# A hybrid diffusion layer on 8 cores: modulation by column blocks, and attention that begins with two chunks of keys

## The chip, the cores and the metric

The kernel runs on the 8 NeuronCores of one Trainium2 chip. Each core computes one of the 8 batch elements by itself, with the same program and no exchange between the cores. The metric is the device time of one execution on the slowest of the eight, in microseconds (us).

## What is computed

One layer, for one batch element per core: 2048 latent tokens of width 1024 and 256 context tokens. Cut to what matters here:

```python
shift_x, scale_x, gate_x = split(silu(c) @ w_ada + b_ada, 3)     # adaLN, w_ada is 1024 x 3072
shift_c, scale_c, gate_c = split(silu(c_ctx) @ w_ada + b_ada, 3)
hx = x * (1 + scale_x) + shift_x                                 # latent tokens
hc = ctx * (1 + scale_c) + shift_c                               # context tokens
px, pc = split(hx @ w_in), split(hc @ w_in)
# compressed keys/values (128 wide), rotary key (32 wide), compressed queries (256 wide)
kn, v = rms_norm(ckv) @ w_ukv        # 8 heads, 64 + 64 wide, context and latent tokens
kr = rope(kr_x), kr_c                # one rotary key for all heads
qn, qr = rms_norm(cq) @ w_uq         # latent tokens only, qr is rotated too
att = softmax((qn @ kn.T + qr @ kr.T) * 96**-0.5) @ v            # 2048 queries, 2304 keys
y_conv = (silu(gc) * bc * conv3(cc * xc)) @ w_out_conv
y_mla = (silu(gm) * att) @ w_out_mla
merged = (sigmoid(g_conv) * y_conv + sigmoid(g_mla) * y_mla) @ w_o
out = layer_norm(2**0.25 * x + gate_x * merged) * ln_g + ln_b
```

## The kernel before

Five engines run lists of instructions written out by hand; semaphores join them. TensorE (PE) multiplies, ScalarE (ACT) does squares, exponentials and part of the copies out of PSUM, VectorE (DVE) the rest of these, GpSimd (POOL) modulates the latent tokens and casts weights, and SyncE (SP) issues every DMA, in one queue.

**The start** (`sync_0`, `gpsimd_0`, `scalar_0`, `tensor_0`, `vector_0`). The 2048 latent columns are four chunks n = 0 to 3 of 512; key chunk ci = 0 is the context, ci = n + 1 is latent chunk n. SP loads two thirds of w_ada in eight row blocks `wa` of 1 MiB (L383), four blocks `wbf` of the input projection (0 compressed keys and values, 1 rotary key, 2 and 3 compressed queries), the context, and x in halves of a chunk (`xst`, L399). A row block adds to all 2048 columns of shift and scale (L574), so these exist only after the last block: DVE copies them out (L700), PE turns them (L580), DVE adds the bias (L703). Then DVE and POOL modulate (L710, L717, L463) and PE compresses chunk by chunk (L602): all four blocks for ci = 1 and 2, only blocks 0 and 1 for ci = 3 and 4. Each chunk then goes through squares (L506), sums over partitions (L628, L634), logarithm and exponential for the root (L516, L519), the norm (L725, L730), the products for keys, values and queries (L644, L651, L661) and their copies out (keys L736 on DVE and L525 on ACT, values L530, queries L755). These products share a ring of four PSUM banks, in the order of the list `UPS`. POOL adds the rotary terms (L471) and a DMA spreads them over the heads (L412).

**The attention loop** (`scalar_1`, `tensor_1`, `vector_1`). A quad is four heads by one chunk of queries; 8 quads by 18 key tiles of 128 give 144 slots. In a slot k, PE computes two times two heads of scores (L857, eight matmuls each time), ACT exponentiates each pair (L816, `pt<-pb`), and PE adds the denominators and the two halves of the values (L875, twelve matmuls). Between the two scores of a slot PE does a piece of other work, a fill: `FILL_ORDER` names the units, `PASSES` how many passes of four matmuls with 512 columns each unit has, and a unit takes two passes a slot (three if it carries ":3"). "k30" is the product for keys of latent chunk 3, head pair 0; "v", "q", "cq" are values, queries and compressed queries, "sq" their sum of squares; "xc", "cc", "bc" are conv branch products of 8 passes. All fills share one PSUM bank: the next unit begins when DVE (for sq, ACT) has read the last one. `SQUARE_AT`, `NORM_AT`, `CONV_AT`, `ATTEND_AT` and `GATE_AT` say behind which slot DVE does its other work. Fills have 284 passes in 142 slots: 126 slots with 2, 8 with 3, 8 with 1; two slots have none.

**Behind the loop** (from L1067 on) stand the remaining projections, the gates, the output product and the layer norm. The change leaves their code as it is, but for the counts waited for.

## Time and profile before

| | us |
|---|---|
| median of 3 runs | 723.42 |
| lowest and highest of the 3 | 721.76, 803.79 |
| span of the profiled execution, slowest core | 719.6 |
| spans of the other cores | 717.5 to 719.3 |
| PE busy | 665.7 (93%) |
| ACT busy | 418.3 (58%) |
| DVE busy | 341.7 (47%) |
| POOL busy | 151.2 (21%) |

The span runs from the first to the last instruction on a core. PE busy is the union of its matmuls with modelled ends, PEld that of its weight loads, which overlap them. A row of the timeline gives start and duration in us, the engine and line of the kernel, what it writes and reads, how many instructions are merged in the row, and in brackets the idle time before it and what ended that. PEclk is the granted TensorE clock as a share of 2.4 GHz.

### The profile page before, as it was taken

Reading aid. Unit: us, or ns where it says so; the run is one execution under the profiler, and the core shown is the slowest. Engines: PE = TensorE matmul, PEld = TensorE weight load, DVE = VectorE, ACT = ScalarE, POOL = GpSimd, SP = SyncE. Lnnn points to the kernel's source line nnn. Section 1 sums busy time; section 2 is a strip of 40 time slices with the busy share of each in tenths; the row PEclk is TensorE's granted clock in tenths of the full one; section 3 lists DMA queues with packets and bytes.
Section 4 is the critical chain, followed back from the end, with each engine's and each line's share of the span. In section 5 each row is a group of like instructions: output and inputs, shape, how many; then the busy total and the mean of one; then the engine's idle time right before and its main releaser. Section 6 shows DMA issues by size and latency. Waiting matters only on the chain.

```text
span 719.6 us, 17778 instructions; the slowest of 8 cores (717.5 to 719.6 us)
## 1 busy us (share of the span) xinstructions
PE 665.7 (93%) x6846; PEld 303.8 (42%) x6879; DVE 341.7 (47%) x445; ACT 418.3 (58%) x504; POOL 151.2 (21%) x121
## 2 busy tenths in 40 slices
PE   3557879999999999999999999999999999999993
PEld 0123334545444444554444444444444444444441
DVE  0044534445436422426333656535345755655667
ACT  1037589999999999999997224333221321222224
POOL 1027410000002000000100434418202232232235
PEclk9989999999999999999999999999999999999997
DMA  8999940222111200000201576724601212212223
GB/s 237 337 324 328 247 108 3 61 90 61 42 36 40 83 2 3 3 2 3 82 10 31 177 245 196 258 90 138 184 3 59 88 61 87 87 60 88 68 80 146
DMA packets 21299, 76.42 MB, mean 106 GB/s; under 512 B 2401, under 2 KB 4961, under 8 KB 19042
## 3 DMA queue, kind: packets, MB, share of 16 engines
q1 hardware_dynamic: 21218, 75.28, 33.5%
q8 instruction: 58, 0.95, 0.6%
q14 instruction: 23, 0.19, 0.1%
HBM read 64.52 MB, written 8.39 MB: 101 GB/s over the span
## 4 chain that ended last, share of the span: by engine, by line
PE 84%; DMA 6%; ACT 3%; DVE 2%; issue 2%; SPq 2%; POOL 1%; DVEq 0%; ACTq 0%; POOLq 0%
PE pb L857 17%; PE pb L1315 15%; PE pb L1067 13%; PE pb L875 12%; PE pb L1324 8%; PE pb L1348 7%; DMA xst<-x_t 6%; PE pb L914 5%; ACT pt L816 2%; PE pb L602 2%; PE pb L910 1%; PE pb L907 1%; SPq L383 1%; POOL hxT L463 1%; SPq L295 1%
## 5 line engine op out<-in xcount | busy, mean ns | idle before, releaser
L816 ACT ACTIVATE pt<-pb 128x1024 bf16<-128x1024 f32 x288 | 281.1, 1022 | 10.0 <-PE pb L857 3.3
L857 PE MATMUL pb<-qT,kT 128*32 128x512 bf16 x2304 | 179.0, 380 | 3.9 <-ACT pt L816 1.8
L1315 PE MATMUL pb<-hxT,wgt 128*128 128x512 bf16 x501 | 115.0, 379 | 0.6
L1067 PE MATMUL pb<-hxT,wbf 128*128 128x512 bf16 x439 | 96.2, 379 | 0.6 <-issue 0.2
L875 PE MATMUL pb<-pt,vals 128*32 128x512 bf16 x1152 | 90.5, 379 | 0.0
L857 PEld LDWEIGHTS pb<-qT,kT 128*32 128x32 bf16 x2304 | 52.4, 94 | 81.9 <-issue 76.6
L1275 ACT ACTIVATE sgc<-pb 128x512 f32<-128x512 f32 x32 | 19.1, 597 | 105.0 <-PE pb L1315 100.4
L1315 PEld LDWEIGHTS pb<-hxT,wgt 128*128 128x128 bf16 x512 | 50.1, 98 | 60.4
L306 POOL CAST wbf<-wst 128x1024 bf16<-128x1024 f32 x11 | 11.6, 1081 | 280.6 <-PE pb L914 147.0
L1067 PEld LDWEIGHTS pb<-hxT,wbf 128*128 128x128 bf16 x448 | 43.8, 98 | 53.0 <-issue 0.4
L914 PE MATMUL pb<-hxT,wbf 128*32 128x512 bf16 x768 | 58.8, 379 | 0.0
L875 PE MATMUL pb<-pt,ones_bf 128*32 128x512 bf16 x576 | 58.4, 379 | 0.0
L1348 PE MATMUL pb<-wo_bf,merged 128*128 128x512 bf16 x250 | 56.7, 379 | 0.3
L1383 DVE TENSOR_TENSOR sgc<-pb,sgc 128x512 f32<-128x512 f32 x32 | 22.1, 692 | 55.3 <-PE pb L1324 55.3
L875 PEld LDWEIGHTS pb<-pt,vals 128*32 128x32 bf16 x1152 | 35.2, 97 | 28.2 <-issue 2.8
L304 ACT CAST wbf<-wst 128x1024 bf16<-128x1024 f32 x13 | 13.6, 1044 | 56.3 <-DMA wst<-w_blk 33.6
L1251 POOL TENSOR_TENSOR mv<-mv,consts 128x1 f32<-128x1 f32 x12 | 17.5, 1456 | 127.3 <-DVE mv L1410 127.3
L1275 ACT ACTIVATE sgl<-pb 128x512 f32<-128x512 f32 x32 | 19.1, 597 | 34.8 <-PE pb L1315 34.7
L1120 ACT ACTIVATE sgm<-pb 128x512 f32<-128x512 f32 x32 | 19.1, 597 | 32.9 <-PE pb L1067 31.7
L1348 PEld LDWEIGHTS pb<-wo_bf,merged 128*128 128x128 bf16 x256 | 25.1, 98 | 30.2
L1253 POOL TENSOR_TENSOR rr<-rr,lnb 128x1024 f32<-128x1024 f32 x12 | 32.0, 2665 | 17.3 <-ACT rr L1263 17.3
L602 PE MATMUL pb<-hxT,wbf 128*128 128x512 bf16 x95 | 25.0, 412 | 10.0 <-DVE ckvn L725 6.3
(140 smaller groups left out, 715.9 us busy)
## 6 DMA issues: line engine op xcount, KB each, us to landing
wst<-w_blk SPq DMA_DIRECT2D x40, 512.0 KB, 5.1
wa<-w_ada SPq DMA_DIRECT2D x8, 1024.0 KB, 17.0
xst<-x_t SPq DMA_DIRECT2D x8, 1024.0 KB, 12.9
out<-rr SPq DMA_DIRECT2D x15, 512.0 KB, 2.6
wst<-x SPq DMA_DIRECT2D x12, 512.0 KB, 3.7
wst<-w_ada SPq DMA_DIRECT2D x8, 512.0 KB, 4.2
wst<-w_o SPq DMA_DIRECT2D x8, 512.0 KB, 4.4
kT<-krot SPq DMA_DIRECT2D x8, 256.0 KB, 8.3
```

Of the source, the lines that this page charges most:

```text
L602: ins = pe.matmul(px_bank(ci, what)[:, :W], lhsT=wbf[what][:, kc * 128:(kc + 1) * 128], rhs=rhs, start=(kc == 0), stop=(kc == 7))
L816: act.activation(out=pt[i % 4][:], in_=Sps[(i + 1) % 2][:], func=AF.Exp, scale=SM_SCALE).then_inc(s_exp, 1)
L857: ins = pe.matmul(Sps[(i + 1) % 2][m:m + 32, j * 512:(j + 1) * 512], lhsT=kT[:, h0 + j, kt * 128 + m:kt * 128 + m + 32], rhs=qT[:, qc % 2, ...
L875: ins = pe.matmul(out[32 * h:32 * h + 32, :], lhsT=lhsT, rhs=pt[(2 * k + h // 2) % 4][:, (h % 2) * 512:(h % 2 + 1) * 512], start=(kt == 0) ...
L914: ins = pe.matmul(fill_ps[m:m + 32, :], lhsT=w[:, c * 128 + m:c * 128 + m + 32], rhs=hxT[:, c, b * 512:(b + 1) * 512], start=(c == 0), sto ...
L1067: ins = pe.matmul(out, lhsT=wbf[k % 5][:, kc * 128:(kc + 1) * 128], rhs=hxT[:, kc, n * 512:(n + 1) * 512], start=(kc == 0), stop=(kc == 7))
L1253: pool.tensor_tensor(out=rr[s][:], in0=rr[s][:], in1=lnb[:], op=ALU.add).then_inc(s_yp, 1)
L1275: act.activation(out=dst[m % 2][:], in_=gbank(m, t), func=AF.Sigmoid).then_inc(s_sig, 1)
L1315: ins = pe.matmul(gbank(m, t), lhsT=wgt[:, 2 * i + t, kc * 128:(kc + 1) * 128], rhs=hxT[:, kc, n * 512:(n + 1) * 512], start=(kc == 0), st ...
L1324: ins = pe.matmul(gbank(m, t), lhsT=wb[:, j, i * 128:(i + 1) * 128], rhs=src[:, j, n * 512:(n + 1) * 512], start=(j == 0), stop=(j == 3))
L1348: ins = pe.matmul(wbank(m, hf), lhsT=merged[n % 2][:, kc, (m % 4) * 128:(m % 4 + 1) * 128], rhs=wo_bf[:, kc, hf * 512:(hf + 1) * 512], sta ...
L1383: dve.tensor_tensor(out=gate[s][:], in0=gbank(m, t), in1=gate[s][:], op=ALU.mult).then_inc(s_mrg, 1)
```

## The change

**Modulation by column blocks.** w_ada's columns for shift and scale are laid out on the host in eight blocks: block kc holds the 128 shift and 128 scale columns of hidden columns kc, for all 1024 rows. With each goes a transfer `front` of 640 KiB: the same hidden columns of latent chunk 0, of the four first weight blocks and of the context. SP issues them in turn. PE computes a block's shift and scale (L603, eight fp32 matmuls in four column groups), compresses the block before it (L621 context, L627 chunk 0, all four projection blocks), and turns and sums the groups (L612, two matmuls of two columns). DVE copies, adds the bias and modulates chunk 0; POOL modulates the context; ACT casts the weights, which stay in `wfirst`. The scaling of w_ukv and w_uq moves from ACT to POOL.

**Fewer keys at the start.** The start prepares key chunks ci = 0, 1 and 2 only, and compresses ci = 2 in one pass over kc (L640). Latent chunks 2 and 3 have their keys compressed, rotated, normed and multiplied out within the loop (units ckv, kr, sk, k, v). x comes in quarters of a chunk (512 KiB, `xq`).

**The loop.** Quads 0 and 1 are cut in two key parts: slots 0 to 9 and 10 to 19 take key tiles 0 to 9 of quads 0 and 1, slots 20 to 27 and 28 to 35 the other eight tiles; the first parts' sums wait in `half` (L1089) and are added in L1093. The fills have 326 passes in 141 slots: 54 slots with 3, 65 with 2, 4 with 4, 18 with 1; three slots have none. The tables for DVE follow.

The diff, cut to its core:

```diff
-
-FILL_ORDER = """cq20 k30 k31 k32 k33 v30 v31 v32 v33 xc00 q10 cq21 q11 cc00 sq20 xc01 q12 q13 cc01:3 xc02 q14 cc02 q15
-q16 q17 xc03 cc03 cq30 q20 q21 cq31 q22 q23 bc00 sq30 q24 bc01 q25 xc10 q26 q27 cc10 xc11:3 q30 q31 cc11:3 q32 q33 xc12:3
-q34 q35 cc12 xc13 q36 q37 cc13 bc02 bc03 bc10 bc11 bc12 bc13""".split()
...
+SEGS = [(0, 0, 10), (1, 0, 10), (0, 10, 18), (1, 10, 18)] + [(quad, 0, 18) for quad in range(2, NQUAD)]
+KSTEP = [(quad, kt, seg) for seg, (quad, a, b) in enumerate(SEGS) for kt in range(a, b)]
+SEG_OF = {quad: seg for seg, (quad, a, b) in enumerate(SEGS) if b == 18}
+
+
+FILL_ORDER = """ckv20:3 kr20:4 sk20 ckv30:3 kr30:4 sk30 k20 k21 k22 k23 v20 v21 k30 v22 k31 k32 k33 v23 v30 v31 v32 v33
+q10 q11 q12 q13 cq20:3 xc00:3 cq21:3 q14 cc00:3 sq20 xc01:3 q15 q16 q17 cc01:3 xc02:3 q20 q21 cc02:3 q22 q23 xc03:3 cc03:3
+cq30:3 q24 q25 cq31:3 q26 q27 bc00:3 sq30 bc01:3 xc10:3 q30 q31 cc10:3 q32 q33 xc11:3 cc11:3 q34 q35 xc12:3 cc12:3 q36 q37
+xc13:3 cc13:3 bc02:3 bc03:3 bc10:3 bc11:2 bc12:2 bc13:2""".split()
...
+SQUARE_AT = {2: ("ckv", 2, 0), 8: ("ckv", 3, 0), 36: ("cq", 2, 0), 40: ("cq", 2, 1), 73: ("cq", 3, 0), 78: ("cq", 3, 1)}
+KNORM_AT = {7: 2, 13: 3}
+NORM_AT = {48: 2, 87: 3}
+CONV_AT = {70: ((0, 0),), 76: ((0, 1),), 81: ((0, 2),), 119: ((1, 0),), 120: ((1, 1),), 123: ((1, 2),)}
+ATTEND_AT = {28: (0, 0, 1), 30: (0, 1, 2), 32: (0, 2, 4), 37: (1, 0, 1), 38: (1, 1, 2), 42: (1, 2, 4), 55: (2, 0, 1),
+             56: (2, 1, 2), 60: (2, 2, 4), 77: (3, 0, 1), 82: (3, 1, 2), 84: (3, 2, 4), 93: (4, 0, 1), 94: (4, 1, 2),
+             98: (4, 2, 4), 109: (5, 0, 1), 110: (5, 1, 2), 114: (5, 2, 4), 126: (6, 0, 1), 127: (6, 1, 2),
+             129: (6, 2, 4)}
+GATE_AT = {42: (0,), 44: (1, 2), 45: (3,), 46: (4,), 52: (5, 6), 54: (7,), 60: (8,)}
...
+STREAM = [("u", 0), ("u", 1), ("u", 2), ("w", 4), ("w", 5)]
...
+UPS = [("sk", 0, 0), ("sk", 1, 0), ("sq", 1, 0)]
+UPS += [("k", _p, c) for _p in range(2) for c in range(4)] + [("v", 0, kt) for kt in range(2)]
+UPS += [("q", 1, h) for h in range(4)] + [("v", 1, kt) for kt in range(2, 6)] + [("q", 1, h) for h in range(4, 8)]
+UPS += [("sk", 2, 0), ("sq", 2, 0)] + [("k", 2, c) for c in range(4)] + [("v", 2, kt) for kt in range(6, 10)]
...
-            sp.dma_start(out=wa[kc][:], in_=wada_d[kc * 128:(kc + 1) * 128, 0:2048]).then_inc(s_wa[kc], 16)
+            sp.dma_start(out=wa[kc][:].rearrange("p k f -> p (k f)"), in_=wada_d[kc]).then_inc(s_wa[kc], 16)
+            sp.dma_start(out=fr[kc][:], in_=front_d[kc]).then_inc(s_fr[kc], 16)
...
+        front_used(2)
         stream_dma(0)
+        tabk_dma(0)
...
-        sp.dma_start(out=xst[0][:].rearrange("p k t -> p (k t)"),
-                     in_=ctxT_d.rearrange("p k t -> p (k t)")).then_inc(s_xst[0], 16)
         stream_dma(2)
-
...
+        tabq_dma(0)
+        for q in range(4):
+            x_dma(1, q)
         tabk_dma(1)
...
         x_dma(2, 0)
         x_dma(2, 1)
+        krot_dma(0)
+        krot_dma(1)
+        x_dma(2, 2)
+        x_dma(2, 3)
         tabk_dma(2)
         x_dma(3, 0)
         x_dma(3, 1)
+        krot_dma(2)
+        x_dma(3, 2)
+        x_dma(3, 3)
...
+        def modulate_context(kc):
+            shift, scale = hx_cols(kc, 1)
+            pool.wait_ge(s_fr[kc], 16)
+            pool.wait_ge(s_mod, kc + 1)
+            pool.tensor_scalar(out=hcT[:, kc, :], in0=fr[kc][:, 1024:1280], scalar1=scale, scalar2=shift, op0=ALU.mult,
+                               op1=ALU.add).then_inc(s_hxc, 1)
...
+        for kc in range(8):
+            modulate_context(kc)
+        scale_up(0)
+        pool.wait_ge(s_wcp, 1)
+        rotary(1)
+        scale_up(1)
+        scale_up(2)
+        for kc in range(8):
+            modulate(1, kc)
+        for kc in range(8):
+            modulate(2, kc)
+        pool.wait_ge(s_hxp, 16)
+        rotary(2)
+        for kc in range(8):
+            modulate(3, kc)
+        pool.wait_ge(s_hxp, 24)
+        rotary(3)
+        w_cast(4)
+        pool.wait_ge(s_wcp, 4)
         rotary(4)
...
+            act.copy(out=wfirst[:, :, kc * 128:(kc + 1) * 128],
+                     in_=fr[kc][:, 512:1024].rearrange("p (b f) -> p b f", b=4)).then_inc(s_wf, 1)
...
+        def mod_product(kc):
+            if kc == 0:
...
             pe.wait_ge(s_wa[kc], 16)
-            for j in range(4):
-                ins = pe.matmul(bank(7)[32 * j:32 * j + 32, :], lhsT=cs[:, kc, :], rhs=wa[kc][:, j * 512:(j + 1) * 512],
+            for k in range(8):
+                j = 32 * (k % 4)
+                ins = pe.matmul(bank(6)[j:j + 32, 0:256], lhsT=cs[:, k, :], rhs=wa[kc][:, k, :], start=(k < 4),
+                                stop=(k >= 4))
+            ins.then_inc(s_modmm, 1)
+
+        def mod_turn(kc):
+            pe.wait_ge(s_modcp, kc + 1)
...
+            for t in range(2):
+                ins = pe.matmul(bank(7)[:, 4 * kc + 2 * t:4 * kc + 2 * t + 2], lhsT=modrow[kc % 2][:, t * 128:(t + 1) * 128],
+                                rhs=pick_sb, start=True, stop=True)
+            ins.then_inc(s_modtp, 1)
+
+        def first_compressed(kc):
+
+            pe.wait_ge(s_wf, kc + 1)
+            pe.wait_ge(s_hxc, kc + 1)
...
+                ins = pe.matmul(px_bank(0, what)[:, :NCTX], lhsT=wfirst[:, what, kc * 128:(kc + 1) * 128], rhs=hcT[:, kc, :],
                                 start=(kc == 0), stop=(kc == 7))
...
+                    ins.then_inc(s_px, 1)
+            pe.wait_ge(s_hxd, kc + 1)
+            for what in range(4):
+                ins = pe.matmul(px_bank(1, what), lhsT=wfirst[:, what, kc * 128:(kc + 1) * 128], rhs=hxT[:, kc, 0:512],
...
+                if kc == 7:
+                    ins.then_inc(s_px, 1)
...
+        def compressed():
+
+            pe.wait_ge(s_ckvn, 2)
+            pe.wait_ge(s_t12, 2)
+            pe.wait_ge(s_cqn, 2)
...
+                pe.wait_ge(s_hxp, kc + 1)
+                for what in range(4):
+                    ins = pe.matmul(px_bank(2, what), lhsT=wfirst[:, what, kc * 128:(kc + 1) * 128],
+                                    rhs=hxT[:, kc, 512:1024], start=(kc == 0), stop=(kc == 7))
+                    if kc == 7:
+                        ins.then_inc(s_px, 1)
...
+        for kc in range(8):
+            mod_product(kc)
+            if kc:
+                first_compressed(kc - 1)
+            mod_turn(kc)
+        first_compressed(7)
         sum_keys(0)
-        compressed(1, 0)
+        sum_keys(1)
+        sum_queries(1)
         keys(0)
-        compressed(1, 1)
-        sum_keys(1)
+        keys(1)
         values(0)
-        compressed(1, 2)
...
+        queries(range(4))
+        values(1)
+        queries(range(4, 8))
+        compressed()
+        sum_keys(2)
+        sum_queries(2)
+        keys(2)
+        values(2)
...
         dve.wait_ge(s_px, 2)
         dve.tensor_copy(out=krot[0][64:128, 0:NCTX], in_=px_bank(0, 1)[64:128, 0:NCTX]).then_inc(s_krc, 1)
+        rotary_terms(1)
         norm_keys(0)
+        norm_keys(1)
         odd_keys(0)
-        rotary_terms(1)
-        norm_keys(1)
-        for ci in range(2, 4):
-            odd_keys(ci - 1)
-            rotary_terms(ci)
-            norm_queries(ci - 1)
-            norm_keys(ci)
-            if ci == 2:
-                queries(range(4))
-        odd_keys(3)
-        rotary_terms(4)
-        queries(range(4, 8))
-        norm_keys(4)
+        norm_queries(1)
+        odd_keys(1)
+        queries(range(8))
+        rotary_terms(2)
+        norm_keys(2)
+        norm_queries(2)
+        odd_keys(2)
+        values(2)
 
...
+            quad, kt, seg = KSTEP[k]
...
-                pe.wait_ge(s_ckvn, 5)
-                pe.wait_ge(s_t12, 8)
+                pe.wait_ge(s_cqn, 4)
             else:
                 pe.wait_ge(s_exp, i - 1)
-            if quad == 0 and p == 0 and kt in (6, 10, 14):
-                pe.wait_ge(s_krl[(kt + 2) // 4], 32)
-                if kt == 14:
-                    pe.wait_ge(*fill_used(("k", 3, 3)))
...
+                if last < 18:
+                    if seg == 0 and part == 0:
+                        dve.wait_ge(s_hxp, 24)
+                    dve.tensor_copy(out=half[quad][part][:], in_=src).then_inc(s_acc, 1)
+                elif first:
+                    if part == 0:
+                        dve.wait_ge(s_acc, 3 * quad + 3)
+                    dve.tensor_tensor(out=dst[:], in0=src, in1=half[quad][part][:], op=ALU.add).then_inc(s_acc, 1)
+                else:
+                    dve.tensor_copy(out=dst[:], in_=src).then_inc(s_acc, 1)
```

PE at the start of the program, before. `wa` is a block of w_ada, `t` the buffer for the turn, `hcT` and `hxT` the modulated context and latent tokens, `ckvn` the normed keys:

```order
L574 MATMUL pb<-wa_73,cs 32x512 x4
L580 MATMUL pb<-ident,t_75 128x128 x4
L602 MATMUL pb<-hcT,wbf_55 128x256 x8
L602 MATMUL pb<-hcT,wbf_56 128x256 x8
L628 MATMUL pb<-sqk,ones_bf 128x256
L602 MATMUL pb<-hxT,wbf_55 128x512 x8
L644 MATMUL pb<-ckvn_87,wukv_bf 128x256 x4
L602 MATMUL pb<-hxT,wbf_56 128x512 x8
```

The same engine and place after the change, from the last block of w_ada on:

```order
L603 MATMUL pb<-wa_73,cs 32x256 x8
L621 MATMUL pb<-hcT,wfirst 128x256 x2
L627 MATMUL pb<-hxT,wfirst 128x512 x4
L612 MATMUL pb<-small_sb,t_84 128x2 x2
L621 MATMUL pb<-hcT,wfirst 128x256 x2
L627 MATMUL pb<-hxT,wfirst 128x512 x4
L662 MATMUL pb<-sqc,ones_bf 128x256
L662 MATMUL pb<-sqk,ones_bf 128x512
L669 MATMUL pb<-sqq,ones_bf 128x512
```

Behind the last block of w_ada there now stand two groups of six compressing matmuls in place of the whole compression of context and chunk 0.

DVE behind the modulation of chunk 0, before. `krot` is the rotary key, `t` its terms, `kT` the keys (L736, on 64 partitions), `qT` the queries:

```order
L759 CAST krot_83<-pb 64x256
L725 TENSOR_TENSOR ckvn_87<-pb,rsk 128x256
L736 CAST kT<-pb 64x256 x4
L745 TENSOR_TENSOR t_75<-pb,tabk 64x512
L747 TENSOR_TENSOR t_76<-pb,tabk 64x512
L725 TENSOR_TENSOR ckvn_88<-pb,rsk 128x512
L736 CAST kT<-pb 64x512 x4
```

The same engine and place after the change, as far as the values of ci = 2, the last DVE work before the loop:

```order
L787 CAST krot_97<-pb 64x256
L768 TENSOR_TENSOR t_84<-pb,tabk 64x512
L770 TENSOR_TENSOR t_85<-pb,tabk 64x512
L746 TENSOR_TENSOR ckvn_101<-pb,rsc 128x256
L746 TENSOR_TENSOR ckvn_102<-pb,rsk 128x512
L759 CAST kT<-pb 64x256 x4
L752 TENSOR_TENSOR cqn<-pb,rsq 128x512 x2
L759 CAST kT<-pb 64x512 x4
L778 TENSOR_TENSOR qT<-pb,tabq_108 128x512 x8
...
L784 CAST vals<-pb 128x512 x4
```

All eight queries now stand in one row, ahead of everything of ci = 2.

PE in one slot of the loop, slot 4, before: scores, one pass for keys of chunk 3, scores, and the sums:

```order
L857 MATMUL pb<-qT,kT 32x512 x8
L898 MATMUL pb<-ckvn_87,wukv_bf 32x512 x4
L857 MATMUL pb<-qT,kT 32x512 x8
L875 MATMUL pb<-pt_867,ones_bf 32x512 x2
L875 MATMUL pb<-pt_868,ones_bf 32x512 x2
```

The same engine and slot after the change, with the last passes of the rotary key product of chunk 2:

```order
L894 MATMUL pb<-qT,kT 32x512 x8
L956 MATMUL pb<-hxT,wfirst 32x512 x16
L894 MATMUL pb<-qT,kT 32x512 x8
L917 MATMUL pb<-pt_872,ones_bf 32x512 x2
L917 MATMUL pb<-pt_873,ones_bf 32x512 x2
```

Between the two scores of slot 4 there stand 16 matmuls where there were four.

## Rows read from the trace of the kernel before

**Rows 1.** Page, part 4: the chain that ended last, by engine.

```profile
PE 84%; DMA 6%; ACT 3%; DVE 2%; issue 2%; SPq 2%; POOL 1%; DVEq 0%; ACTq 0%; POOLq 0%
```

**Rows 2.** Windows: stretch, length, busy time by engine, PEclk, DMA share, GB/s.

```profile
0.00:30.00 30.00, 13.15 (x56) 1.62 (x56) 0.17 (x1) 2.78 (x3) 3.15 (x15) 1.00 0.89 277
30.00:45.00 15.00, 7.97 (x33) 3.03 (x29) 4.94 (x12) 4.40 (x6) 1.94 (x2) 1.00 0.99 331
45.00:60.00 15.00, 10.67 (x43) 4.90 (x44) 5.76 (x11) 8.08 (x14) 6.47 (x9) 0.77 1.01 322
75.00:90.00 15.00, 12.31 (x48) 5.00 (x48) 8.42 (x14) 9.86 (x19) 5.21 (x7) 0.89 1.06 248
46.00:49.00 3.00, 0.00 (x0) 0.08 (x1) 2.23 (x4) 0.00 (x0) 1.95 (x2) 0.59 1.01 336
60.00:66.00 6.00, 4.01 (x17) 1.57 (x17) 2.52 (x4) 4.25 (x8) 3.59 (x6) 1.00 1.00 329
80.00:83.00 3.00, 1.49 (x7) 0.39 (x4) 2.45 (x4) 2.61 (x6) 1.93 (x3) 1.00 1.11 230
95.47:390.20 294.73, 290.29 (x5164) 139.30 (x5158) 117.52 (x137) 283.67 (x294) 9.60 (x9) 1.00 0.14 39
```

**Rows 3.** Timeline of the start: w_ada's last block, its turn, modulation.

```profile
32.15 1.94 PE L574 MATMUL pb<-wa,cs 128*32 128x512 f32 x8 [1.76 <-DMA wa<-w_ada]
35.05 1.08 PE L580 MATMUL pb<-ident,t 128*128 128x128 f32 x4 [0.96 <-DVE t L700]
...
42.92 1.39 DVE L717 TENSOR_SCALAR hxT<-xst,mod 128x512 bf16<-128x512 f32 x2 [2.28 <-DMA xst<-x_t]
...
58.50 3.02 POOL L463 TENSOR_SCALAR hxT<-xst,mod 128x512 bf16<-128x512 f32 x4 [1.20 <-DMA xst<-x_t]
```

**Rows 4.** Timeline of the start: one chunk's steps from compression to queries.

```profile
52.84 1.45 DVE L736 CAST kT<-pb 64x256 bf16<-64x256 f32 x4 [4.14 <-PE pb L644]
...
71.77 2.48 DVE L755 TENSOR_TENSOR qT<-pb,tabq 128x512 bf16<-128x512 f32 x4 [1.38 <-PE pb L661]
...
76.51 0.60 ACT L506 ACTIVATE sqk<-pb 128x512 bf16<-128x512 f32 x1 [1.13 <-PE pb L602]
76.74 2.52 DVE L736 CAST kT<-pb 64x512 bf16<-64x512 f32 x4 [2.48 <-PE pb L644]
...
78.36 1.89 PE L602 MATMUL pb<-hxT,wbf 128*128 128x512 bf16 x8
...
80.61 0.69 ACT L516 ACTIVATE rsk<-pb,consts 128x512 f32<-128x512 f32 x1 [0.29 <-PE pb L628]
...
81.39 0.63 ACT L519 ACTIVATE rsk<-rsk 128x512 f32<-128x512 f32 x1
...
81.93 1.29 DVE L730 TENSOR_TENSOR cqn<-pb,rsq 128x512 bf16<-128x512 f32 x2
...
92.63 2.38 ACT L530 CAST vals<-pb 128x512 bf16<-128x512 f32 x4 [1.21 <-PE pb L651]
...
92.76 0.38 PE L651 MATMUL pb<-wukv_bf,ckvn 128*128 128x512 bf16 x1 [0.22 <-DVE qT L755]
```

**Rows 5.** Timeline of the loop: exponentials (ACT L816) of slot 0 on, and two long runs.

```profile
95.47 8.90 ACT L816 ACTIVATE pt<-pb 128x1024 bf16<-128x1024 f32 x9 [0.46 <-PE pb L857]
...
149.40 2.97 ACT L816 ACTIVATE pt<-pb 128x1024 bf16<-128x1024 f32 x3
...
154.26 20.14 ACT L816 ACTIVATE pt<-pb 128x1024 bf16<-128x1024 f32 x20
...
320.13 35.74 ACT L816 ACTIVATE pt<-pb 128x1024 bf16<-128x1024 f32 x36 [0.18 <-PE pb L857]
```

**Rows 6.** Timeline of PE in slot 94, a slot with three passes, to slot 95.

```profile
288.72 0.62 PE L857 MATMUL pb<-qT,kT 128*32 128x512 bf16 x8
289.15 0.83 PE L914 MATMUL pb<-hxT,wbf 128*32 128x512 bf16 x12
...
290.87 0.62 PE L857 MATMUL pb<-qT,kT 128*32 128x512 bf16 x8
```

## What the change was predicted to do

> **What bounds the kernel now.** I read the chain that ended last first: the span hangs on PE for 84% and on DMA for 6% [rows 1]. The windows tell where: in the first 60 us the DMA share is 0.89 to 1.01 while PE is busy for less than three quarters, and in the loop, from the first exponential at 95.5 us to 390.2 us, PE is busy for 290.3 of 294.7 us at full clock and ACT for 283.7 [rows 2]. So the start is bound by the load, then by a chain through ACT and DVE, and the loop by PE and ACT together. An exponential follows the last after 0.99 us (36 in 35.74 us), so a slot with two passes takes 1.99 us [rows 5]; a slot with three takes 2.15 us, from 288.72 to 290.87 us, and there PE alone sets the pace [rows 6]. Behind the loop the work is the same before and after, so two terms remain: when the first exponential starts, and how long 144 slots take.
>
> **The start, first part: the load.** Before, the last block of w_ada has landed at 32.1 us [rows 3]. By then 8.31 MB (0 to 30 us at 277 GB/s) and 0.70 MB more had moved [rows 2], against 8.43 MB asked for so far: some 0.6 MB of later transfers run along. After, w_ada and front are 8.39 + 5.24 MB, with the 0.04 MB of small 13.67 MB, so 14.27 MB must move. 13.28 MB have moved by 45 us, and then it goes at 322 GB/s [rows 2]: front 7 lands at 48.1 us. Up to latent chunk 1 there follow w_ukv, w_uq, two tables and x, 4.19 MB more: 18.46 MB, at 61.1 us. POOL modulates its last two pieces by 62.7 us (3.02 us for four [rows 3]).
>
> Per block, 5.2 us of load stand against PE's 1.94 us for shift and scale [rows 3], 1.1 us for six compressing matmuls (0.22 each with 512 columns, from 1.89 us for eight [rows 4]) and under 0.5 us for the turn (half of L580's 1.08 us [rows 3]): 3.5 us, hidden by the load. Behind the last landing: PE ends block 6 (1.1), turns (0.4), DVE adds (0.2) and modulates (0.7, half of 1.39 [rows 3]), PE compresses (1.1), and handovers take 0.4: context and chunk 0 are compressed at 52.0 us.
>
> **The start, second part: the chain to the first scores.** Durations are those of [rows 4] throughout. ACT squares four times (0.6 each, less for the context: 2.2), then logarithm and exponential for the context's keys (1.3): 55.5. DVE norms (0.4); ACT's next root is out at 56.8, the norm of ci = 1 at 57.6. Then DVE is the chain, since all this is queued on it in order: odd keys of the context 1.45, two query norms 1.29, odd keys of ci = 1 2.52, four queries 2.48, which ends at 65.4. ACT reads values meanwhile. The ring of four banks adds one turn: the last value product waits for the fourth query's bank, ACT reads it, and only then goes the last query product: 0.2 + 0.5 + 0.6 + 0.4 (a product starts 0.22 us after the bank is free and the copy follows), 67.1. In PE's queue the compression of ci = 2 stands behind it, although its input was there at 62.7. It takes 32 matmuls, 7.1 us: 74.2. PE has little to do from 52 to 67 us. A stretch in which it idled had a clock of 0.59, one with 4.0 of 6 us busy kept 1.00 [rows 2]; in 45 to 60 us the mean was 0.77. I add 1.0 us, halfway between no loss and 1.9 us for some 4 us at 1.2 GHz: 75.2.
>
> Then the same chain once more: three squares 1.8, root 1.3, norm 0.7, query norms 1.29 (the second root is out 0.6 later and lies between), odd keys 2.52, the last value product 0.4: scores at 83.9, first exponential at 84.6 us, 10.9 us earlier than 95.5 [rows 5]. Rotary keys and their DMAs, POOL's scaling and casts, and the wait of sums for four value copies on DVE (2.8 us, behind three scores and an exponential) lie beside this; the last may cost 0.5 us.
>
> **The loop.** The passes go from 284 to 326: 42 more, for compressed and rotary keys (32), sums (2), keys and values (8) of two chunks or one. At 0.21 us a pass (twelve matmuls take 0.83 us, eight 0.62 [rows 6]) they would cost 8.8 us on a PE without a gap. By slots: 46 more with three passes, each 0.17 longer than 1.99 (7.8 us); four with four, each 0.17 and another 0.21 longer (1.5 us); two more pairs of logarithm and exponential on ACT. Such a pair lengthens four exponentials from 3.97 to 4.86 us (from 149.40 to 154.26 [rows 5]), 0.9 each: 1.8 us. Slots with one pass gain nothing, as ACT takes its 1.99 us. DVE: a value product of one slot is now read in the same slot at five places, which the sums wait for (0.7 for the copy, of which scores cover 0.4; 0.2 to 0.3 each), and the copies behind the first part of quad 1 (three of 0.7) meet those of keys: 0 to 2.0 us, I take 1.2, near the middle, since convolutions and reciprocals are spread thinner than before, which gains something too. Sum: 12.3 us.
>
> At one place the Trainium skill would have it otherwise. PE is busy for 290.3 of 294.7 us, but its weight loads for only 139.3 [rows 2]. Its page "Perfetto Trace Analysis" (Identifying the Most-Contended Engine) says that matmul busy share is not a good measure of headroom and weight load share is; by that the added passes find room, and the 9.3 us of longer slots fall away. The 2.15 us of a slot with three passes speak against it, so I take the rows.
>
> **Sum.** 719.6 - 10.9 + 12.3 = 721.0 us of span. The runs' median lies 3.8 us above the span of the profiled execution, so 724.8 us.
>
> **Rivals.**
> - *The passes hide.* The loop grows by 3.0 us only: 715.5 us. For it: PE's gaps of 4.4 us and weight loads under half. Against it: [rows 6].
> - *The start gains more*, because ACT and DVE overlap better than my chain and ci = 2 is compressed behind its landing (62.7 + 0.9 us), with the second chain of 8.7 us behind: first exponential at 73 us at best. Halfway to that, 79 us, gives 719.2; the bound 713.2. Against it: DVE's queue is in order, and so is PE's.
> - *The load is slower in smaller pieces.* 75 to 90 us, with more small transfers, moved 248 GB/s at a share of 1.06 [rows 2]. 15% off 0.32 MB/us delays front 7 by some 7 us: 731.8. Against it: 30 to 60 us mixed pieces of 1 MiB and 512 KiB at 322 to 331 GB/s. The page "DMA: Bandwidth & Descriptors" (Bandwidth) of the Trainium skill asks for 1 MiB or more per DMA; front has 640 KiB and x now 512 KiB, so by that rule this rival is the forecast.
> - *On the other side: PE at 1.2 GHz in the first 48 us.* Then a block takes 7.0 us of PE against 5.2 of load, 1.8 longer for seven or eight blocks: 13 to 14 us, 738 us. It decides once the clock stays low over more than half of the blocks. Against it: with 13.15 of 30 us busy the clock was 1.00 [rows 2], and PE does more there now.
> - *The change does nothing to the start*, if DVE's chain is 5 us longer than worked out (each handover 0.3 longer): 730 us.
>
> **How the numbers follow.** Forecast, within 4 us of 724.8: 0.55. Passes hide 0.10, start gains more 0.15, load slower 0.08, longer chain 0.07, PE slow 0.05. About 2% (14.5 us) is what a measurement of this kernel can tell from no change: below 708.9 lie only two of the gaining rivals together (0.03), above 737.9 PE slow or two delays together (0.04), 0.93 lie between. The range for 8 in 10 reaches from the hidden passes to the slower load: 715 to 732.
>
> **What would show it.** In the new profile: front 7 landed and its block's products at 46 to 50 us; compression of context and chunk 0 done at 52; the compression of ci = 2 starting at 67 and not at 63, behind the last query; the first exponential at 84.6; slots with three passes at 2.15 us, with one at 1.99; and the loop 12 us longer than 294.7. The prediction is wrong if the loop grows by less than 6 us, or if the first exponential comes before 79 or after 90 us.

## The result, and the profile of the changed kernel

| | before | changed |
|---|---|---|
| time, median of 4 executions each | 723.04 us | 728.48 us |
| span of the profiled execution (core 6 in both) | 719.6 us | 727.5 us |
| first exponential, core 6 (median of the 8 cores) | 95.5 (94.3) us | 86.6 (85.5) us |
| first to last exponential, core 6 (median) | 291.4 (291.1) us | 308.3 (306.3) us |
| behind the last exponential, core 6 | 332.7 us | 332.6 us |

The ratio is 1.0085, 95% interval 1.007 to 1.01: slower, by less than 2%. In some executions one die has a lower granted clock and takes longer (803.79 us in one of the four before); ratios and the medians of the experiments leave these out, and E1 to E4, where nearly all were such, are read from cores 0 to 3, the undisturbed die.

The forecast was 724.8 us. On core 6 the start gave 8.9 us (forecast 10.9), and from the first to the last exponential the loop took 16.9 us more (forecast 12.3). The 294.7 us that the prediction calls the loop reach 3.3 us behind the last exponential; the table's 291.4 us do not.

The start first. These rows are the timeline of core 6 of the changed kernel (start in us, length in us, engine, line, operation; in brackets the idle time ahead and who ended it).

```profile
46.92 1.93 PE L603 MATMUL pb<-wa,cs 128*32 128x256 f32 x16 [2.52 <-DMA wa<-w_ada_blk]
49.30 0.62 ACT L538 CAST wfirst<-fr 128x512 bf16<-128x512 f32 x1 [4.45 <-DMA fr<-front]
...
52.77 1.02 PE L627 MATMUL pb<-hxT,wfirst 128*128 128x512 bf16 x4
52.92 0.38 ACT L544 ACTIVATE sqc<-pb 128x256 bf16<-128x256 f32 x1 [3.01 <-PE pb L621]
...
56.95 5.66 POOL L498 TENSOR_SCALAR wuq_bf<-wst,small_sb 128x1024 bf16<-128x1024 f32 x2 [0.24 <-POOL krot L504]
...
62.60 9.04 POOL L490 TENSOR_SCALAR hxT<-xq,mod 128x512 bf16<-128x512 f32 x12
...
63.08 3.57 PE L696 MATMUL pb<-cqn,wuq_bf 128*128 128x512 bf16 x8 [0.43 <-POOL wuq_bf L498]
...
69.85 7.07 PE L640 MATMUL pb<-hxT,wfirst 128*128 128x512 bf16 x31
...
76.36 0.60 ACT L544 ACTIVATE sqk<-pb 128x512 bf16<-128x512 f32 x1 [7.14 <-PE pb L640]
...
85.43 1.90 PE L894 MATMUL pb<-qT,kT 128*32 128x512 bf16 x16 [0.23 <-issue]
...
86.58 1.94 ACT L842 ACTIVATE pt<-pb 128x1024 bf16<-128x1024 f32 x2 [3.73 <-PE pb L894]
...
88.55 1.52 PE L956 MATMUL pb<-hxT,wfirst 128*32 128x512 bf16 x12
...
92.10 0.83 PE L956 MATMUL pb<-hxT,wfirst 128*32 128x512 bf16 x12
```

The last w_ada block's product starts at 46.9 us and the last piece of front is cast at 49.3; the compression of context and chunk 0 ends at 53.8 (four matmuls from 52.77); that of ci = 2 begins at 69.85, directly behind the last query product, and takes 7.07 us. ACT squares its first block, the key latents, already at 76.36. POOL scales each half of w_uq in 2.84 us, so the pieces of token chunk 1 are modulated only from 62.60 on. Over the eight cores the medians are 48.5 us for the last cast, 51.8 for the context's square, 68.8 for the start of the compression of ci = 2, 75.4 for its square: core 6, which the span goes by, was about 1 us later than the middle of the cores throughout.

Windows of the same core (length, busy time of each engine, granted clock PEclk, DMA share, GB/s), to be read against [rows 2]:

```profile
0.00:30.00 30.00, 14.34 (x97) 7.93 (x98) 4.35 (x11) 5.25 (x7) 5.29 (x17) 0.94 0.90 271
30.00:45.00 15.00, 9.27 (x76) 5.22 (x78) 3.71 (x11) 1.85 (x3) 2.60 (x4) 0.89 0.99 327
60.00:75.00 15.00, 13.72 (x47) 4.65 (x47) 8.36 (x13) 4.72 (x10) 12.33 (x14) 0.75 1.04 273
75.00:90.00 15.00, 10.47 (x59) 3.37 (x62) 8.36 (x13) 8.97 (x14) 7.89 (x11) 0.70 0.59 159
86.58:394.90 308.32, 298.51 (x5313) 151.03 (x5308) 135.73 (x165) 288.85 (x296) 17.41 (x19) 0.99 0.17 49
120.00:200.00 80.00, 73.65 (x1285) 35.77 (x1285) 45.24 (x59) 72.28 (x75) 0.00 (x0) 1.00 0.21 60
```

The pieces of 640 KiB and 1 MiB together moved 327 GB/s. The low clock of 75 to 90 us reaches into the loop on this core and not on core 1. Here are the same four microseconds, core 6 first:

```profile
86.00:90.00 4.00, 3.58 (x40) 1.21 (x32) 0.99 (x2) 2.96 (x3) 1.26 (x2) 0.50 0.98 270
```

```profile
86.00:90.00 4.00, 4.00 (x80) 2.05 (x72) 0.00 (x0) 3.66 (x4) 1.18 (x2) 1.00 0.62 200
```

At 0.50 (1.2 GHz) core 6 did 40 matmuls where core 1 did 80 at 1.00 (2.4 GHz), and a fill of twelve took 1.52 us at 88.55 and 0.83 us at 92.10. On cores 1 and 4, back at full clock by 85.3 us, slots 0 and 1 took 4.2 us together; on the six others, at 0.50 up to 89 to 91 us, 5.7 to 6.1 us.

Between 120 and 200 us, PE has 6.35 us of gaps, where the whole loop before had 4.4 [rows 2]. The waits of the loop say where some of them are (waiting operation, whom it waited for: total us, times, longest):

```profile
ACT pt L842 <- PE pb L894: 13.8, 23, 3.7
...
PE pb L917 <- DVE vals L1014: 2.6, 5, 0.5
```

And this is one of the five, the product v30, in the timeline:

```profile
143.91 0.40 PE L947 MATMUL pb<-wukv_bf,ckvn 128*32 128x512 bf16 x4
144.13 0.62 PE L894 MATMUL pb<-qT,kT 128*32 128x512 bf16 x8
144.26 1.94 ACT L842 ACTIVATE pt<-pb 128x1024 bf16<-128x1024 f32 x2 [0.49 <-PE pb L894]
144.43 0.69 DVE L1014 CAST vals<-pb 128x512 bf16<-128x512 f32 x1 [1.74 <-PE pb L947]
145.27 0.40 PE L917 MATMUL pb<-pt,ones_bf 128*32 128x512 bf16 x4 [0.52 <-DVE vals L1014]
...
146.69 1.94 ACT L842 ACTIVATE pt<-pb 128x1024 bf16<-128x1024 f32 x2 [0.49 <-PE pb L894]
```

PE makes the value tile, then scores, then stands for 0.52 us until DVE has copied the tile that the weighted sums of the same slot read; the next scores are late by that much and ACT idles for 0.49 us. From 144.26 to 146.69 us it is 2.43 us, not 1.99.

Slots 22 and 23, the two longest of this stretch, show another wait. DVE copies the three sums of the first part of quad 1, comes late to the keys, and PE's next product for keys waits for their bank twice:

```profile
133.27 1.89 DVE L1089 COPY half<-pb 128x512 f32<-128x512 f32 x3
...
136.72 0.40 PE L944 MATMUL pb<-ckvn,wukv_bf 128*32 128x512 bf16 x4 [0.55 <-DVE kT L1012]
...
138.98 0.40 PE L944 MATMUL pb<-ckvn,wukv_bf 128*32 128x512 bf16 x4 [0.35 <-DVE kT L1012]
```

Slot by slot, in the medians over the cores of the time from one slot's first exponential to the next one's, with 1.97 us as the even slot, the growth is as follows. It is 15.0 us; core 6 had 1.9 us more.

| slots | excess before | excess after |
|---|---|---|
| units with three passes (4 units before, 27 after) | 1.7 us | 10.1 us |
| four passes, and the slot behind | 0 | 1.7 us |
| logarithm and exponential (2 pairs, 4 pairs), with one stall of 1.3 us before (slot 4, see E8) | 3.2 us | 3.8 us |
| slots 0 and 1 | 0 | 1.8 us |
| slots 22 to 28 (2.51, 2.96 and five times 2.43 us) | in the rest | 3.8 us |
| the rest | 3.7 us | 2.3 us |

### The profile page after: what moved, and what is told of

It is laid out like the page before. It is cut to its first block, busy times and chain, and to the rows that moved or that the text cites. A ratio compares the mean times of both kernels' runs of the same rounds, so it can differ in the third digit from the quotient of the medians.

```text
span 727.5 us, 18314 instructions; the slowest of 8 cores (720.8 to 727.5 us)
## 1 busy us (share of the span) xinstructions
PE 671.0 (92%) x7062; PEld 319.8 (44%) x7097; DVE 355.5 (49%) x477; ACT 412.8 (57%) x491; POOL 159.8 (22%) x126
## 4 chain that ended last, share of the span: by engine, by line
PE 84%; DMA 4%; DVE 4%; ACT 3%; issue 3%; SPq 2%; POOL 0%; DVEq 0%; ACTq 0%; POOLq 0%
PE pb L894 16%; PE pb L1401 15%; PE pb L1153 13%; PE pb L917 12%; PE pb L1410 8%; PE pb L1434 7%; PE pb L963 5%; DMA wa<-w_ada_blk 4%; ACT pt L842 2%; PE pb L956 2%; PE pb L959 1%; SPq L420 1%; PE pb L640 1%; SPq L419 1%; PE pb L696 1%
## 5 line engine op out<-in xcount | busy, mean ns | idle before, releaser
L842 ACT ACTIVATE pt<-pb 128x1024 bf16<-128x1024 f32 x288 | 286.3, 1023 | 23.2 <-PE pb L894 13.8
L894 PE MATMUL pb<-qT,kT 128*32 128x512 bf16 x2304 | 180.8, 383 | 3.3 <-ACT pt L842 1.8
L1153 PE MATMUL pb<-hxT,wbf 128*128 128x512 bf16 x439 | 96.2, 379 | 0.6 <-issue 0.2
L894 PEld LDWEIGHTS pb<-qT,kT 128*32 128x32 bf16 x2304 | 60.2, 95 | 73.2 <-issue 49.2
L963 PE MATMUL pb<-hxT,wbf 128*32 128x512 bf16 x768 | 55.5, 379 | 0.1
L603 PE MATMUL pb<-wa,cs 128*32 128x256 f32 x128 | 12.2, 513 | 22.5 <-DMA wa<-w_ada_blk 22.5
L1410 PE MATMUL pb<-ycv,woc_bf 128*128 128x512 bf16 x126 | 32.6, 379 | 0.1
```

The source lines that it names most:

```text
L842: act.activation(out=pt[i % 4][:], in_=Sps[(i + 1) % 2][:], func=AF.Exp, scale=SM_SCALE).then_inc(s_exp, 1)
L894: ins = pe.matmul(Sps[(i + 1) % 2][m:m + 32, j * 512:(j + 1) * 512], lhsT=kT[:, h0 + j, kt * 128 + m:kt * 128 + m + 32], rhs=qT[:, qc % 2, ...
L963: ins = pe.matmul(fill_ps[m:m + 32, :], lhsT=w[:, c * 128 + m:c * 128 + m + 32], rhs=hxT[:, c, b * 512:(b + 1) * 512], start=(c == 0), sto ...
L1153: ins = pe.matmul(out, lhsT=wbf[k % 5][:, kc * 128:(kc + 1) * 128], rhs=hxT[:, kc, n * 512:(n + 1) * 512], start=(kc == 0), stop=(kc == 7))
L1410: ins = pe.matmul(gbank(m, t), lhsT=wb[:, j, i * 128:(i + 1) * 128], rhs=src[:, j, n * 512:(n + 1) * 512], start=(j == 0), stop=(j == 3))
```

## Experiments

E1 to E4 share one chip, E5 to E8 a second, E9 to E12 a third. The changed kernel did not run on their chip, so they are held against its first profile, slot by slot: a difference of a microsecond or two in the whole loop is not evidence there.

**E1, two passes instead of three.** Is it the passes that make the loop long?

```diff
-            for c in range(c0, c1):
+            for c in ((c0, c0 + 2) if c1 - c0 == 3 else range(c0, c1)):
```

> Every slot of the changed kernel that has three fill passes leaves the middle one out (the 27 units given three passes to a slot are then sums over six of eight parts, so their values are not those of the reference); slots, waits, copies and transfers stay. Theory (PE sets the pace of these slots): each unit's three slots fall from 1.95 + 2.16 + 2.16 us to about 1.97 us each, 0.37 us for 27 units, so the loop falls by 10 us and the time to about 718.5 us. Rival (passes hide in PE's weight-load headroom or in gaps, and the loop is longer for the handovers to DVE): it falls by less than 3 us, to 725.5 us or more, and slots 22 to 28 stay as the longest.

Die 0 took 717.4 us for its median core (median of 7 executions), where E2 to E4, which keep all passes, took 722.4 to 724.2, and the kernel before 717.4. From the first exponential to the first one of the last slot it was 299.1 us on those cores against 305.5 of the changed kernel: 6.4 us less, not 10, and 0.6 of it came from slots 0 and 1, where the clock of the start decides (E4). Slots behind three passes fell from 2.16 to 1.95 to 1.99 us nearly everywhere, as in slot 102 (changed kernel first, then E1; scores L894, fill L963):

```profile
308.75 0.62 PE L894 MATMUL pb<-qT,kT 128*32 128x512 bf16 x8
309.19 0.83 PE L963 MATMUL pb<-hxT,wbf 128*32 128x512 bf16 x12
...
310.91 0.62 PE L894 MATMUL pb<-qT,kT 128*32 128x512 bf16 x8
```

```profile
300.47 0.62 PE L894 MATMUL pb<-qT,kT 128*32 128x512 bf16 x8
300.90 0.62 PE L963 MATMUL pb<-hxT,wbf 128*32 128x512 bf16 x8
...
302.42 0.61 PE L894 MATMUL pb<-qT,kT 128*32 128x512 bf16 x8
```

310.91 less 308.75 is 2.16 us; 302.42 less 300.47 is 1.95. The rival of the hidden passes asked for less than 3 us and is out. What was missing from the 10 us went to one stall of PE of 0.9 us at slot 84, to units that DVE's convolutions and reciprocals slow down anyway, and to two stretches at a granted clock of 0.81 (E9 takes them up).

**E2, the wait for values behind the denominators.**

```diff
-            if quad == 0 and kt >= 10:
-                pe.wait_ge(*fill_used(("v", (kt - 2) // 4, (kt - 2) % 4)))
             for part in range(3):
+                if part == 1 and quad == 0 and kt >= 10:
+                    pe.wait_ge(*fill_used(("v", (kt - 2) // 4, (kt - 2) % 4)))
```

> In the changed kernel the weighted sums of a slot wait for their value tile in front of the first part (the denominators, which read no values). Here that wait stands behind the first part. Theory (slots 23 to 28 are long, 2.96 and five of 2.43 us, because the product of values of the same slot goes through a DVE copy that PE waits for, 0.5 us each): the denominators' four matmuls, 0.21 us, then run during the copy, six slots fall by 0.2 us each, and the time falls by 1.0 to 1.2 us. Rival (the slots are long for ACT's exponentials or for the waits of scores on keys): no change beyond 0.2 us.

Five slots, 24 to 28, fell from 2.43 to 2.22 us each, and slot 29 from 2.19 to 1.95: 1.3 us. One of them:

```profile
138.51 1.94 ACT L842 ACTIVATE pt<-pb 128x1024 bf16<-128x1024 f32 x2 [0.28 <-PE pb L894]
138.68 0.69 DVE L1014 CAST vals<-pb 128x512 bf16<-128x512 f32 x1 [1.52 <-PE pb L947]
138.81 0.40 PE L917 MATMUL pb<-pt,ones_bf 128*32 128x512 bf16 x4
139.52 0.61 PE L917 MATMUL pb<-pt,vals 128*32 128x512 bf16 x8 [0.31 <-DVE vals L1014]
...
140.73 1.94 ACT L842 ACTIVATE pt<-pb 128x1024 bf16<-128x1024 f32 x2 [0.28 <-PE pb L894]
```

PE's wait went from 0.52 to 0.31 us and ACT's from 0.49 to 0.28. So the same-slot value tile is the cause in these. Slots 22 and 23 (2.51 and 2.95 us) did not move: the expectation counted six slots where five hang on values. The whole loop, to the last slot's first exponential, was 305.1 us against 305.5.

**E3, the values one slot earlier.**

```diff
-FILL_ORDER = """ckv20:3 kr20:4 ... v32 v33
+FILL_ORDER = """ckv20:4 kr20:4 ... v32 v33 --
```

> The first late unit (latents of chunk 2) takes four passes to a slot in place of three, so the whole row of units up to the last values lies one slot earlier; the slot left over behind them stays empty, and all later units stay where they are. Values are then ready one slot before the sums that read them. Theory: slots 22 to 28 fall from 2.51, 2.96 and five times 2.43 us to about 2.0 us, 3.6 us in all, against 0.4 us for slots with four passes at 2.37: time down by about 3 us, to 725.5 us. Rival (these slots are long for another reason than same-slot values, such as copies of keys on DVE): less than 1 us, and the long slots move along with the units.

Slots 24 to 28 fell to 1.95 to 1.99 us, and slot 23 to 2.22; slots 22 to 28 together fell by 3.1 us, for 3.6 expected. Up to slot 30 the loop was 2.1 us shorter than the changed kernel's (67.4 against 69.6 us), the four passes cost 1.0 us by slot 12 where I had said 0.4, and the keys' jam moved ahead, to slots 15 (2.45), 21 (2.69) and 22 (2.50). Behind slot 30 most of it was lost again: the whole loop was 304.9 us against 305.5, and the 3 us expected of the time did not show. The theory holds for five slots; the two or three longest hang on the wait for DVE's copies shown above, which E11 spreads, among other edits.

**E4, PE kept busy in the start.**

```diff
+        def warm(n):
+            for _ in range(n):
+                pe.matmul(bank(3), lhsT=wfirst[:, 0, 0:128], rhs=hxT[:, 0, 0:512], start=True, stop=True)
...
+                warm(1)
                 ring_free(key)
```

> From the compression of chunk 0 to the first scores PE gets some 40 extra matmuls (128x512, into a bank that is free there, their results unused): four ahead of the context's keys, six ahead of the keys of chunk 1, one ahead of each product of keys, values and queries. Theory (PE idles there, its granted clock is 0.70 to 0.79 in the windows from 45 to 90 us, and the queries' eight matmuls take 3.57 us where 1.8 would do, the first two slots of the loop 2.32 and 3.45 us where 2.0 would do): the clock stays near 1.0, the first exponential comes 1.5 to 2.5 us earlier and slots 0 and 1 give back 1.5 us: 724.5 to 725.5 us. Rival (the chain through ACT and DVE sets the start, and the added matmuls stand in its way): no change or up to 1 us slower.

The clock did what was meant (windows of core 1):

```profile
60.00:75.00 15.00, 14.31 (x65) 6.21 (x65) 6.71 (x11) 3.88 (x9) 11.29 (x16) 1.00 0.99 268
75.00:90.00 15.00, 13.00 (x148) 5.60 (x152) 7.42 (x13) 11.05 (x15) 7.75 (x10) 1.00 0.77 176
```

Yet from the context's square to the first exponential it took 33.3 us, against 33.5 in E5 with the clock at 0.77 to 0.90. Taken in two at the square of ci = 2, the chain shows why. The first part took 23.7 us against 23.3, so the added matmuls cost something there. The second took 9.6 us on every core against 10.2 on every core of E5, and the first sixteen score matmuls in it 1.05 us where the changed kernel took 1.90 (85.43 above):

```profile
82.30 1.05 PE L905 MATMUL pb<-qT,kT 128*32 128x512 bf16 x16 [0.28 <-issue]
```

So the low clock costs the second part 0.6 us, and the theory's 1.5 to 2.5 us were too many. Slots 0 and 1 gained: 4.16 us together on every core, against medians of 4.7 to 5.9 without the added matmuls. A stall of 1.2 us at slot 18 and one at slot 83 took it back, and the loop was 306.8 us, not shorter.

**E5, the changed kernel again; E6, w_ukv scaled by ACT.**

```diff
-        scale_up(0)
+        act.activation(out=wukv_bf[:], in_=wst[0][:], func=AF.Copy, scale=gkv_sb).then_inc(s_wca, 1)
```

> The changed kernel as it is, once more, as a base for the runs beside it. 728.5 us by the first measurement; first exponential at 84.9 us and 305.5 us from the first to the last (medians of cores 0 to 3); slots 22 to 28 at 2.51, 2.96 and five times 2.43 us.

> w_ukv is scaled and cast by ACT, behind its eight casts and ahead of its first square, in place of POOL (2.84 us there), so that POOL comes to w_uq and to the modulation of chunk 1 earlier. Theory (POOL's three scalings hold up the queries: the first query product waited 0.43 us for w_uq, and the compression of chunk 1 of the tokens begins 2.7 us later than forecast because PE's products are slow and DVE follows them, not for its input): first exponential 0.4 us earlier, time down by 0.4 us. Rival (POOL's modulation, done at 68.6 us and not at 62.7 as forecast, is what holds the compression): its start falls by over 1.5 us with POOL's, and the first exponential with it. Against both: if w_ukv lands after 51 us, ACT's squares are late by as much.

E5: 729.1 us, ratio 1.0129 (1.0116 to 1.0142) to the kernel before on this chip. E6: 729.05 us. ACT takes 1.15 us where POOL takes 2.84, and POOL had chunk 1 modulated at 64.9 us instead of 66.3 (medians of the cores), but the first exponential came at 84.2 against 84.0. The compression of ci = 2 started at 67.4 us in E6 and at 67.2 in E5, right behind the last query product in both. POOL is not on the chain; both theory and rival promised something, and neither came.

**E7, w_ada first.** This undoes the turns of the two loads.

```diff
         for kc in range(8):
             sp.dma_start(out=wa[kc][:].rearrange("p k f -> p (k f)"), in_=wada_d[kc]).then_inc(s_wa[kc], 16)
+        for kc in range(8):
             sp.dma_start(out=fr[kc][:], in_=front_d[kc]).then_inc(s_fr[kc], 16)
```

> The eight blocks of w_ada are asked for first and the eight pieces of front behind them, where the changed kernel asks for them in turns; nothing else moves. Theory (the last landing of the same 13.7 MB decides): modulation and compression of a piece then cost 1.7 us of PE and under 1 us of DVE against 2.0 us for its load, so the compression of context and chunk 0 ends within 0.7 us of 53.8 us, and the time stays within 0.7 us. Rival (turns are what hides the work): the products pile up behind the load, and the first exponential comes 2 to 6 us later.

736.3 us, 7.2 us slower than E5 (ratio 1.0226, 1.0213 to 1.0239); the first exponential at 90.2 instead of 84.0 us. The last cast of front was at 47.0 us as in E5 (47.4), so the load ended no later. But PE's queue has each block's product behind the compression of the piece before, and so works through all eight behind the first front:

```profile
41.81 0.38 PE L622 MATMUL pb<-hcT,wfirst 128*128 128x256 bf16 x2 [0.40 <-POOL hcT L484]
42.11 1.02 PE L628 MATMUL pb<-hxT,wfirst 128*128 128x512 bf16 x4
42.97 0.50 PE L613 MATMUL pb<-small_sb,t 128*128 128x2 f32 x4
43.40 1.07 PE L604 MATMUL pb<-wa,cs 128*32 128x256 f32 x16
44.88 0.38 PE L622 MATMUL pb<-hcT,wfirst 128*128 128x256 bf16 x2 [0.40 <-POOL hcT L484]
```

3.07 us a piece, at full clock, against 2.0 us of load: the rival had it, though the 6.2 us lie just above its 2 to 6. My 1.7 us had left out the block's own product and the turn, which wait in the same queue. Most of what the change gains in the start (8.8 us in the medians) hangs on the turns, in this order of PE's queue.

**E8, key latents of chunk 2 in the start.** Eight matmuls go where PE waits for ACT's squares; the loop is rid of a unit, and the values lie one slot earlier.

```diff
-FILL_ORDER = """ckv20:3 kr20:4 sk20 ckv30:3 kr30:4 sk30 ...
+FILL_ORDER = """kr20:3 sk20 ckv30:3 kr30:3 sk30 ...
         sum_queries(2)
+        for c in range(8):
+            ins = pe.matmul(bank(3), lhsT=wfirst[:, 0, c * 128:(c + 1) * 128], rhs=hxT[:, c, 1024:1536],
+                            start=(c == 0), stop=(c == 7))
```

> The key latents of token chunk 2, three slots of the loop in the changed kernel, are compressed in the start: eight matmuls with 512 columns behind the query sums of chunk 1, where PE waits for ACT (80.35 us less 78.5), copied out by ACT behind its last even keys. Of the three slots, one each goes to the two units of rotary keys (three passes in place of four to a slot), and one brings all units up to the last values a slot earlier. Theory: the start stays within 0.5 us; in the loop the unit's excess (0.4 us), four slots with four passes (0.9 us, of which 0.7 come back for two more with three passes) and the waits for values of the same slot (2.5 to 3 us in slots 22 to 28) go: down by 3 to 4 us, 725 us. Rival (what is moved into the start is paid there, as the chain from ACT to DVE runs on PE's order): first exponential 1 to 2 us later, and less than 2 us gained.

730.25 us, no gain. The first exponential came 0.4 us later than in E5, of which 0.2 fell behind the context's square; slots 22 to 30 gave 3 us, but slot 16, which has one pass, took 4.6 us (median), 3.4 to 5.2. PE stood still amid the four matmuls of one part, with nothing to wait for:

```profile
122.30 0.40 PE L931 MATMUL pb<-pt,ones_bf 128*32 128x512 bf16 x3
124.06 0.09 PEld L931 LDWEIGHTS pb<-pt,ones_bf 128*32 128x32 bf16 x1 [1.86 <-issue]
124.06 0.39 PE L931 MATMUL pb<-pt,ones_bf 128*32 128x512 bf16 x1 [1.36 <-issue]
```

In the trace's transfers, a packet of 16 KiB on the instruction queue q8 ran on that core from 121.58 to 122.65 us; on all eight cores the stall ended 1.3 to 1.4 us behind the end of such a packet. Large loads of the gate's rows ran at the time, at a mean share of 0.78 from 116 to 124 us. The stall of slot 4 in the kernel before (3.24 us) ended 1.3 to 1.6 us behind one.

**E9 to E12, four kernels side by side.** E10 puts the load of the gate's rows behind exponential 64, on top of E8. E11 adds E2's edit, other places for the fills and matmuls ahead of the first scores.

```diff
         krot_dma(4)
-        stream_dma(5)
 ...
+        sp.wait_ge(s_exp, 64)
+        stream_dma(5)
         tabq_dma(2)
```

```diff
-... k20 k21 k22 k23 v20 v21 k30 v22 k31 k32 k33 v23 v30 v31 v32 v33 --
-q10 q11 q12 q13 cq20:3 ... bc03:3 bc10:3
+... k20 k21 k22 k23 k30 k31 v20 k32 v21 v22 k33 v23 v30 v31 v32 v33
+q10 q11 q12 q13 cq20 ... bc03 bc10
```

> The kernel before, once more, with a profile, as a base beside the three other runs. Theory (the stretches at a granted clock of 0.81 that the changed kernel showed near 263 and 363 us in the last profiles, and not in its first, come from the chip and meet any kernel): the loop of the kernel before has them too, at about the same places, and is 1 to 3 us longer than the 290.2 us of its first profile. Rival (they are an answer to the changed kernel's denser loop): none here, 290.2 us.

> The kernel with the latents of chunk 2 in the start, and one edit more: the load of the gate's rows and all loads behind it on the queue wait until exponential 64 (slot 31), so that no large load runs while slots 15 to 20 do. There PE stood still for 1.9 to 3 us amid four matmuls, with no wait, until a 16 KB packet of instructions had come, in all cores but one. Theory (the instructions are late because large loads hold the DMA engines): slot 16 falls from 4.6 to about 2.1 us, and the time by 2.5 us. Rival (the instruction fetch comes at its own pace whatever else moves): the stall stays within 0.5 us.

> Everything that gave something: latents of chunk 2 in the start, gate rows late, the wait for values behind the denominators, seven more spread units (the last keys of chunk 3 two slots apart, so that DVE is through with the first part of quad 1 before it copies them; three units with two passes to a slot instead of three), and some dozen idle matmuls of PE ahead of the first scores. Theory: from the loop of the changed kernel, 305.4 to 308 us, go 3 us (values of the same slot), 1.0 us (slots 0 and 1 at full clock), 0.9 us (slots 21 and 22) and 1.1 us (three units): 6 us in all, 723 us where the changed kernel takes 729. It would then still not beat the kernel before by a difference that can be measured. Rival (gains in single slots are lost again to stalls of PE's instructions elsewhere): 726 us or more.

> The changed kernel beside the kernel before with profiles of both on one chip. First exponential 84 to 85.5 us, loop 305.4 us without stretches of low clock and 308 us with them; the time 5.5 to 9 us over that of the kernel before.

| | median | ratio to before | first exp. | to the last slot | slot 16 |
|---|---|---|---|---|---|
| E9 before | 719.69 us | 0.9992 (0.9981 to 1.0004) | 92.8 us | 290.1 us | 1.95 us |
| E12 changed | 729.67 us | 1.0131 (1.0112 to 1.015) | 83.4 us | 307.5 us | 2.15 us |
| E10 | 727.61 us | 1.0108 (1.0087 to 1.0129) | 83.6 us | 304.7 us | 2.18 us |
| E11 | 723.24 us | 1.0042 (1.0026 to 1.0058) | 84.8 us | 300.7 us | 2.26 us |

E10: slot 16 fell from 4.6 to 2.18 us. With the large loads gone (three packets between 116 and 124 us where there had been 592) the stall went too. It stayed at slot 50, where loads still run: 3.12 us there in E10, 2.99 in E8, 1.95 in the changed kernel. E11: 6.4 us faster than the changed kernel, for 6 forecast, and still 0.4% slower than before: slots 0 and 1 take 4.15 us together, slots 22 to 28 1.95 to 2.16 us each, and none from 12 to 34 is over 2.3 us. Its first exponential came 1.4 us later than E12's, but neither the dozen added matmuls nor the latents in the start did it: the context's square, ahead of both, was 2.0 us later already (51.6 against 49.5 us), and from there E11 took 33.2 us against 33.7. What delayed the load or the first products in that execution is not shown.

E9 against E12 bears on the clock. Windows of the slowest core of each, the kernel before first:

```profile
262.00:278.00 16.00, 16.00 (x296) 7.70 (x286) 2.77 (x4) 15.57 (x17) 0.00 (x0) 1.00 0.01 2
364.00:380.00 16.00, 15.91 (x296) 7.37 (x288) 2.59 (x4) 15.47 (x17) 0.00 (x0) 1.00 0.01 4
```

```profile
262.00:278.00 16.00, 16.00 (x256) 9.28 (x252) 5.89 (x6) 14.06 (x17) 0.00 (x0) 0.84 0.18 68
364.00:380.00 16.00, 16.00 (x256) 8.15 (x248) 2.58 (x4) 14.09 (x14) 0.00 (x0) 0.83 0.09 36
```

All eight cores of E12 have at least one stretch of 4 to 15 us at a granted clock of 0.81 near 263 or 363 us; no core of E9 has one. PE did 256 matmuls in 16 us instead of 296. The rival was right as far as one profile each can tell: the changed loop has these stretches, and the loop before has none in either of its two profiles. They cost 2.1 us here (307.5 against 305.4 us in the first profile, which has no such stretch). They do not account for the step from 1.0085 to 1.0131 by themselves: the changed kernel's time rose by 1.2 us from the first series to E12, and that of the kernel before fell by 3. Why that first execution had none stays open.

## Why the prediction held, and where it missed

The time lay 3.7 us above the forecast and inside the range of 715 to 732 us, and within 2% of before as the likeliest case had it. That it lay so near is in part luck. The span was forecast at 721.0 us and was 727.5, 6.5 us more: 2.0 from the start and 4.6 from the loop. The step from span to time took 2.8 us of it back, and that step was wrong itself. Of the steps:

- **Load: right.** Forecast were front 7 at 48.1 us and the compression of context and chunk 0 done at 52.0; the median core cast the piece at 48.5 and ended the compression at 52.7, and core 6 was 1 us behind. The rival that pieces under 1 MiB are slow is out: 327 GB/s against 331 before [rows 2]. The Trainium skill ("DMA: Bandwidth & Descriptors", Bandwidth) asks for 1 MiB or more per DMA; pieces of 640 KiB in turns with 1 MiB lost no more than that here.
- **Chain up to ci = 2: right sum, by luck.** ACT's square of ci = 2 was forecast for 75.2 us and came at 75.4 on the median core (76.4 on core 6). But the compression began at 68.8 us on the median core (69.85 on core 6), 1.7 later than the 67.1 forecast. It took 7.07 us, for 7.1. Two things that the sum had wrong made up for the late start: the square waits for the first of the four blocks alone and comes 0.56 us before the compression ends, and the 1.0 us for a low clock did not fall due there. "Its input was there at 62.7" is wrong too: POOL scales 128x1024 in 2.84 us, three times, and the last piece was modulated at 68.6 (core 6). It cost nothing, as E6 shows: PE's queue, in which the last query product stands in front, is what the compression waited for.
- **Second chain: 0.8 us too short** (10.2 us for 9.4 to the first exponential). The low clock, which the forecast charged to the first chain, fell due here: with the clock kept up, E4 took 9.6. With core 6's lateness this leaves -8.9 in place of -10.9.
- **Three and four passes: right.** Forecast 7.8 and 1.5 us, measured 8.4 (10.1 less 1.7) and 1.7; two more pairs of logarithm and exponential, forecast 1.8, measured 1.9. E1 shows that the passes are paid for, with 6.4 us. The Trainium skill ("Perfetto Trace Analysis", Identifying the Most-Contended Engine) judges TensorE's headroom by weight loads, not by matmul busy time. They were at 49% of the loop, so by that the passes found room; this case disagrees, they cost what [rows 6] said.
- **DVE handovers, 1.2 us: the term that failed.** Slots 22 to 28 alone cost 3.8 us, nearly twice the upper end of 2.0. "0.7 for the copy, of which scores cover 0.4; 0.2 to 0.3 each" left out the two handovers around the copy: 0.52 us of wait are left, not 0.3. And the keys' copies behind the three of quad 1 cost 1.5 us in two slots by themselves.
- **Missing from the sum: slots 0 and 1.** PE of core 6, busy for 3.48 of the 6 us up to 81 us, comes out of the start with a granted clock of 0.50, and scores and fills of twelve take longer there: 1.8 us. The cores of one profile show it (5.7 to 6.1 us where the clock stayed low, 4.2 where it did not), and E4 and E11 get most of it back.
- **Also missing: the stall at slot 4.** The kernel before lost 1.3 us to it and the changed kernel had none, which helped by chance.
- **From span to time:** 1.0 us, not 3.8. The 3.8 set a median of three executions against the span of one; within one execution it is 728.55 against 727.5 us, and in E9 719.74 against 718.7.

What became of the rivals: the passes did not hide, the start did not gain more, the load was not slower, and PE of core 6 kept 0.89 to 0.94 of its clock in the first 45 us. The longer loop came from the forecast's own DVE term being too small, from slots 0 and 1, and from core 6, which took 1.9 us more than the slots of the median core add up to.

## What to carry to other kernels

Work moved out of a start that waits for loads into a loop without slack on PE is paid in full, pass by pass: here 9 us gained and 15 lost. Before that, look for idle stretches in the start itself; E8's eight matmuls cost at most 0.4 us there. In a software-pipelined loop let a tile be made a full step before it is read: the copy in between costs its duration plus two handovers, and that in both engines that work in lock step. And where loads and the work on them share an in-order queue, the order of the loads has to match the queue's (E7: 7 us).

## What the runs showed of the hardware

PE can stand still for 0.8 to 2.5 us inside a run of matmuls with nothing to wait for (slot 16 of E8), and on every core it went on 1.3 to 1.4 us behind the end of a 16 KiB packet of instructions. Large loads have a part in it: E10 took them away from slot 16 and the stall with them, and it stayed at slot 50, where they run. They are not enough for it. In the first profile of the changed kernel 352 such packets came during the loops of its eight cores, some of them amid large loads, and no core stood still in this way for as much as 0.6 us. What else it takes stays open. The Trainium skill ("Runtime: NRT & Kernel Launch", Instruction fetch mechanics) says that instructions are fetched in blocks of 16 KiB at a cost that is mostly hidden; size and "mostly" agree, and slot 16 of E8 shows what it costs where it is not hidden. The place moves with the program: slot 4 in the kernel before (3.24 us in its first profile), 18 in E4, 16 and 50 in E8, 50 alone of these in E10. Single-slot gains of 1 us can be lost to it, so small edits are better judged by slots than by the total.

A loop that keeps PE at nearly all of its time was granted 0.81 of the clock for 4 to 15 us in places, near 263 and 363 us, where the kernel before was not in its two profiles. E1 and E11, with fewer passes, had such stretches too, so how dense is too dense stays open. The Trainium skill ("TensorE: Matmul & The Clock Gate", Part 1: The HAM clock gate) tells of a peak-current limit that takes a whole die to 13/16 of the clock once three of its cores run dense matmuls, and holds it while the load lasts. 13/16 is 0.8125, the value of these stretches. The rest does not agree with E12: near 263 us all cores of die 1 had one, but of die 0 only cores 2 and 3, near 362 us only cores 0 and 1 of it, and none lasted over about 15 us while the loop went on.
